# Gathering each expert's rows in transposed form straight from x1, in a one-core MoE block

## The chip, the core and the metric

The kernel runs on one core of one Trainium2 chip. The metric is the device time of one execution in microseconds (us). Before the change it is 1140.57 us, the median of three runs (1139.09, 1140.57 and 1141.27).

## What is computed

One residual block on 256 tokens of width 1024, all in float32. A first part (projections, sparse attention, a pooling mixer, an output projection) gives `x1`. The part that matters here is the second one, a mixture of 32 experts of which each token uses 4:

```python
h2 = rmsnorm(x1, ffn_norm_g)                 # x1 * rsqrt(mean(x1^2) + eps) * g
logits = h2 @ router_w + router_b
topv, topi = top_k(logits, 4);  w = softmax(topv)
for e in range(32):
    gu   = h2 @ w1[e] + b1[e]                # 1024 -> 2048
    gate = min(gu[:, :1024], 7);  lin = clip(gu[:, 1024:], -7, 7)
    act  = (lin + 1) * gate * sigmoid(1.702 * gate)
    out += combine[:, e] * (act @ w2[e] + b2[e])
x = x1 + out
```

The weights of one expert are 12 MB (w1 8 MB, w2 4 MB); all 32 experts have 384 MB, and each is read once.

## The kernel before, in words

**Storage.** Expert weights stream through a ring of ten 2 MB slots. An expert has four chunks of w1 and two of w2, in the order w1(0), w1(1), w2(0), w1(2), w2(1) and so on. SyncE issues all these loads in one queue; a load waits until TensorE has used the chunk that lay in its slot ten chunks earlier. TensorE waits for the chunk that it is about to use.

**Tokens of an expert.** Only the tokens that chose expert e are computed, in up to 64 slots. A 0/1 matrix `pick` (256 tokens x 64 slots, as two tiles of 128 x 64) says which token stands in which slot; VectorE builds it (`build_pick`, L346). `put` is the same with the routing weight in it, for the way back.

**Getting the rows.** `gather` (L275) multiplies `pick` with the normalized rows `xn` (x1 times the inverse root mean square, made by VectorE at L825). `pick` is the stationary operand, 64 columns wide, so two such matmuls stand side by side in the array, one for each half of the 1024 columns of `xn`; the moving operand is 512 wide. A float32 matmul is two instructions in the trace, so a gather is 8 instructions of `128*64 128x512`. The result is rows by columns, in the bank `ps_gather`. ScalarE copies it to SBUF (`rows_out`, L654), TensorE transposes it in four 128 x 128 pieces (`transpose_rows`, L291), and VectorE multiplies the transposed rows with the norm's gain on the way to `hTe` (`rowsT_out`, L360). `hTe` is the stationary operand of the first GEMM, `up` (L314), also 64 columns wide.

For expert 0 alone the rows are made another way, by `gather_first` (L284): blocks of 128 columns of `xn` (every second column, from a step of two) are the stationary operand, 128 columns wide, and `pick` moves, 64 wide. The result is transposed already. This is 16 matmuls, 32 instructions of `128*128 128x64`.

**Order on TensorE.** It is written out by hand. The loop over e issues: `up(e+1)` (64 instructions, L314), the gather of expert e+2, `down(e)` (32, L329), the transposes of expert e+1's activations (L320), the row transposes of expert e+2 (L291), then a wait for `out_ok` (ScalarE's copy of the result of `down(e)`, L670), `scatter` (8, L338), the transposes of `put` (L296), and the bias rows of the next expert (8, L304). Once, at e = 16, four matmuls (L1146) add `x1` to the output banks.

**Order on the other engines.** VectorE, per expert: four instructions of the gated unit (L870 to L878), `bias_pick`, L360, the next `pick` and `put`. ScalarE, per expert: sigmoid, row copy (L654), result copy (L670), activation copy (L658), `putT` copy (L666).

In the trace's names, `128*64 128x512` is a matmul whose stationary operand has 128 rows and 64 columns and whose moving operand has 128 partitions of 512. `every(ap, step, j)` takes each step-th column of a block.

Of the kernel before, what the change touches and what calls it, by code (L numbers as in the profile page):

```python
# [20 lines left out]
ALU = mybir.AluOpType  # L21
# [3 lines left out]
P = 128  # L25
BANK = 512
# [10 lines left out]
SLOTS = 64  # L37
# [3 lines left out]
def block_kernel(nc, x, attn_norm_g, w_in, q_norm_g, k_norm_g, pool_w, pool_b, pool_scale,  # L41
                 w_branch_attn, w_branch_pool, w_out, ffn_norm_g, router_w, router_b,
                 expert_w1, expert_b1, expert_w2, expert_b2, out):
    _, T, D = x.shape
# [35 lines left out]
    with ExitStack() as ctx:  # L80
# [3 lines left out]
        def sem(name):  # L84
            return ctx.enter_context(nc.semaphore(name))
# [5 lines left out]
        def scratch(slot, at, size):  # L91
# [32 lines left out]
        hTe, act_e, gate_e, sig_e, lin_e, actT_e = (work[:, i] for i in range(6))  # L124
        out_e, rows_e = work[:, 6], work[:, 7]
        g2_rows = work[0:KD // W1_ROWS, 7, 0:W1_ROWS * P]
# [62 lines left out]

        pick_ok, gathered, hTe_ok, gemm1, gate_ok, sig_ok, half_ok, glu_ok = (  # L190
            sem(n) for n in "pick_ok gathered hTe_ok gemm1 gate_ok sig_ok half_ok glu_ok".split())
        put_ok, put_ps, put_sb, actT_ps, actT_sb, gemm2, out_ok, lin_ok, rows_ok, rowsT_ps, scattered = (
            sem(n) for n in "put_ok put_ps put_sb actT_ps actT_sb gemm2 out_ok lin_ok rows_ok rowsT_ps scattered".split())
        acc_done = sem("acc_done")

        f_w, f_pick, f_ps, f_hT, f_g1, f_gate, f_sig, f_lin, f_half, f_glu, f_actT, f_actTs, f_g2, f_out, f_ids, f_rows, f_rowsT = (
            sem("f_" + n) for n in "w pick ps hT g1 gate sig lin half glu actT actTs g2 out ids rows rowsT".split())

# [73 lines left out]
        def gather(pe, tt):  # L272

            for half in range(2):
                mm = pe.matmul(ps_gather[SLOTS * half:SLOTS * (half + 1), :], pick[:, tt, :],  # L275
                               xn[:, tt, half * BANK:(half + 1) * BANK], start=(tt == 0), stop=(tt == TT - 1))
            return mm

        def gather_first(pe, tt):


            for k in range(KD):
                at = (k % 4) * P + (k // 4) * SLOTS
                mm = pe.matmul(ps_gather[:, at:at + SLOTS], every(xn[:, tt, :], W1_ROWS, k), pick[:, tt, :],  # L284
                               start=(tt == 0 and k == 0), stop=(tt == TT - 1), skip_group_check=True)
            return mm

        def transpose_rows(pe):

            for j in range(4):  # L290
                mm = pe.transpose(ps_gather[:, j * P:(j + 1) * P], every(rows_e, W1_ROWS, j), ident[:, :])  # L291
            return mm
# [51 lines left out]
        def build_pick(ids, e):  # L344
            for tt in range(TT):
                last = nc.vector.tensor_scalar(pick[:, tt, :], ids[:, 0:SLOTS], place[:, tt, bass.ds(e, 1)], None, ALU.is_equal)  # L346
            return last
# [152 lines left out]
        def _(act):  # L500
# [150 lines left out]

            def rows_out(e):
                act.wait_ge(gathered, e)
                nc.scalar.copy(rows_e, ps_gather[:, :]).then_inc(rows_ok, 1)  # L654

            def actT_out(e):
# [16 lines left out]
            putT_out(0)  # L673
            rows_out(1)
            actT_out(0)
            for e in range(E - 1):
                sigmoid_gate(e + 1)
                if e + 2 < E:
                    rows_out(e + 2)
                out_out(e)  # L680
                actT_out(e + 1)
                putT_out(e + 1)
# [4 lines left out]
            with act.If(most_reg > FIRST_SLOTS):  # L687
                with act.Fori(0, PASSES * E) as n:
                    act.wait_ge(f_ps, n + 1)
                    nc.scalar.copy(putT[:, :], ps_out[:, 0:T])  # L690
                    nc.scalar.copy(rows_e, ps_gather[:, :]).then_inc(f_rows, 1)
# [13 lines left out]
        def _(dve):  # L705
# [104 lines left out]
            def choose(tt):  # L810
# [13 lines left out]
                nc.vector.tensor_scalar(rsum[:, tt, 0:1], rt8[:, tt, 0:1], -1.0, None, ALU.mult).then_inc(s["rt_top"], 1)  # L824
                nc.vector.tensor_scalar(xn[:, tt, :], xs[:, tt, :], rstd, None, ALU.mult)  # L825

# [100 lines left out]
        def _(pe):  # L927
# [258 lines left out]
            pe.wait_ge(s["first_pick"], 1)  # L1186
            gather_first(pe, 0)
            project_out(1, hi_b, bank[0][:, 0:BANK // 2], range(7, 8))
# [13 lines left out]
            pe.wait_ge(s["first_pick"], 2)  # L1202
            gather_first(pe, 1).then_inc(rowsT_ps, 1)
            add_x1(1)
# [49 lines left out]
            def transpose_rows_expert(e):  # L1254
                pe.wait_ge(rows_ok, e)
                transpose_rows(pe).then_inc(rowsT_ps, 1)

# [10 lines left out]
            transpose_act_expert(0)  # L1268
            transpose_rows_expert(1)
            for e in range(E - 1):  # L1270
# [23 lines left out]
            with pe.If(most_reg > FIRST_SLOTS):  # L1294
                with pe.Fori(0, PASSES * E) as n:
                    pe.wait_ge(f_pick, n + 1)
                    transpose_put(pe)
                    for tt in range(TT):
                        mm = gather(pe, tt)
                    mm.then_inc(f_ps, 1)  # L1300
                    pe.wait_ge(f_rows, n + 1)
                    transpose_rows(pe).then_inc(f_rowsT, 1)
                    pe.wait_ge(f_hT, n + 1)
# [40 lines left out]
```

## Time and profile before

| | |
|---|---|
| median of three runs | 1140.57 us |
| the profiled execution's own time | 1139.39 us |
| its span, first to last instruction | 1137.7 us |
| TensorE matmul busy | 1083.0 us, 95% |
| TensorE weight loads busy | 423.5 us, 37% |
| VectorE / ScalarE busy | 195.9 us, 17% / 139.7 us, 12% |
| read from HBM | 431.14 MB, 380 GB/s over the span |
| chain that ended last | 64% TensorE, 35% DMA |

The busy shares are means over two parts: some 220 us of attention and routing, and then the loop over the experts. Matmuls are pipelined and their ends are modelled, so a stretch in which TensorE is busy throughout is not proof that it is at its peak; what it waits for has to be read from the waits and from the loads of stationary operands (PEld), which are instructions of their own.

### The profile page before, as it was taken

Reading aid. Unit: us, or ns where it says so; the run is one execution under the profiler, and the core shown is the slowest. Engines: PE = TensorE matmul, PEld = TensorE weight load, DVE = VectorE, ACT = ScalarE, POOL = GpSimd, SP = SyncE. Lnnn points to the kernel's source line nnn. Section 1 sums busy time; section 2 is a strip of 40 time slices with the busy share of each in tenths; the row PEclk is TensorE's granted clock in tenths of the full one; section 3 lists DMA queues with packets and bytes.
Section 4 is the critical chain, followed back from the end, with each engine's and each line's share of the span. In section 5 each row is a group of like instructions: output and inputs, shape, how many; then the busy total and the mean of one; then the engine's idle time right before and its main releaser. Section 6 shows DMA issues by size and latency. Waiting matters only on the chain.

```text
span 1137.7 us, 11181 instructions
## 1 busy us (share of the span) xinstructions
PE 1083.0 (95%) x4926; PEld 423.5 (37%) x4926; DVE 195.9 (17%) x499; ACT 139.7 (12%) x285; POOL 14.9 (1%) x34
## 2 busy tenths in 40 slices
PE   7999999999999999999999989999999999999996
PEld 5474544733333333333333333333323333333332
DVE  1630011311211111111111111111111111111111
ACT  2114111201100001010000000000000000000001
POOL 0004000000000000000000000000000000000000
PEclk9999999999999999999999999999999999999999
DMA  9824526699999999999999999999999999999995
GB/s 346 322 105 148 220 75 262 273 424 429 427 429 425 429 427 428 427 428 429 426 429 427 428 427 429 427 427 428 427 428 429 427 428 427 429 426 429 427 428 217
DMA packets 41954, 432.94 MB, mean 381 GB/s; under 512 B 4252, under 2 KB 5808, under 8 KB 17328
## 3 DMA queue, kind: packets, MB, share of 16 engines
q1 hardware_dynamic: 40272, 431.26, 90.6%
q10 hardware_dynamic: 1632, 0.95, 0.3%
q8 instruction: 40, 0.66, 0.2%
q14 instruction: 10, 0.08, 0.0%
HBM read 431.14 MB, written 1.05 MB: 380 GB/s over the span
## 4 chain that ended last, share of the span: by engine, by line
PE 64%; DMA 35%; DVE 1%; ACT 0%; issue 0%; DVEq 0%; ACTq 0%
DMA ring<-in_expert_w_dram 34%; PE bank L314 23%; PE bank L329 11%; PE bank L956 9%; PE bank L338 4%; PE bank L1112 2%; PE bank L1092 2%; PE bank L304 2%; PE bank L275 2%; PE bank L320 1%; PE bank L1017 1%; PE bank L291 1%; PE bank L296 1%; PE bank L946 1%; PE bank L1039 0%; PE bank L284 0%
## 5 line engine op out<-in xcount | busy, mean ns | idle before, releaser
L314 PE MATMUL bank<-ring,work 128*64 128x512 f32 x2048 | 450.5, 595 | 19.0 <-DMA ring<-in_expert_w_dram 19.0
L314 PEld LDWEIGHTS bank<-ring,work 128*64 128x64 f32 x2048 | 142.3, 137 | 324.9 <-issue 280.2
L329 PE MATMUL bank<-ring,work 128*64 128x512 f32 x1024 | 229.5, 594 | 19.5 <-DMA ring<-in_expert_w_dram 19.0
L329 PEld LDWEIGHTS bank<-ring,work 128*64 128x64 f32 x1024 | 72.2, 137 | 170.9 <-issue 135.2
L870 DVE TENSOR_SCALAR work<-bank 128x512 f32<-128x512 f32 x32 | 22.1, 692 | 480.0 <-PE bank L314 480.0
L956 PE MATMUL bank<-ring 128*128 128x512 f32 x224 | 98.5, 594 | 0.0
L650 ACT ACTIVATE work<-work 128x512 f32<-128x512 f32 x32 | 20.2, 630 | 515.8 <-DVE work L870 515.8
L338 PE MATMUL bank<-work,putT 64*128 64x512 f32 x256 | 63.6, 615 | 0.8 <-ACT work L670 0.8
L360 DVE TENSOR_TENSOR work<-bank,vecs 128x512 f32<-128x512 f32 x32 | 22.1, 692 | 228.3 <-PE bank L291 227.2
L956 PEld LDWEIGHTS bank<-ring 128*128 128x128 f32 x224 | 41.8, 190 | 48.4 <-issue 48.2
L275 PE MATMUL bank<-xn,pick 128*64 128x512 f32 x248 | 58.6, 593 | 0.0
L670 ACT COPY work<-bank 128x512 f32<-128x512 f32 x32 | 18.8, 587 | 220.3 <-PE bank L329 220.3
L304 PE MATMUL bank<-b_rows,bias_pick 32*64 32x512 f32 x256 | 34.8, 612 | 0.7 <-DVE logit L816 0.4
L275 PEld LDWEIGHTS bank<-xn,pick 128*64 128x64 f32 x248 | 17.6, 137 | 35.2 <-issue 35.2
L338 PEld LDWEIGHTS bank<-work,putT 64*128 64x128 f32 x256 | 22.1, 186 | 21.1 <-issue 17.5
L1112 PE MATMUL bank<-ring,xn 128*128 128x512 f32 (+1 forms) x80 | 28.6, 508 | 0.0
L320 PEld LDWEIGHTS bank<-ident,work 128*128 128x128 f32 x128 | 17.9, 209 | 26.5 <-issue 25.1
L351 DVE TENSOR_SCALAR put<-slot_id,place,weight 128x128 f32<-128x128 f32 x64 | 19.3, 344 | 38.5 <-PE bank L296 38.5
L320 PE MATMUL bank<-ident,work 128*128 128x128 f32 x128 | 24.0, 310 | 0.5 <-DVE work L878 0.5
L874 DVE SCALAR_TENSOR_TENSOR work<-work 128x512 f32<-128x512 f32 x32 | 22.2, 693 | 3.3
L878 DVE TENSOR_TENSOR work<-work 128x512 f32<-128x512 f32 x32 | 22.2, 692 | 1.1
L871 DVE TENSOR_SCALAR work<-bank 128x512 f32<-128x512 f32 x32 | 21.8, 681 | 0.0
(179 smaller groups left out, 443.5 us busy)
## 6 DMA issues: line engine op xcount, KB each, us to landing
ring<-in_expert_w_dram SPq DMA_DIRECT2D x191, 2048.0 KB, 42.1
ring<-in_w_in_dram SPq DMA_DIRECT2D x8, 2048.0 KB, 19.7
ring<-in_w_out_dram SPq DMA_DIRECT2D x2, 2048.0 KB, 7.8
ring<-in_w_branch_attn_dram SPq DMA_DIRECT2D x1, 2048.0 KB, 8.2
ring<-in_w_branch_pool_dram SPq DMA_DIRECT2D x1, 2048.0 KB, 7.6
ring<-in_w_in_dram SPq DMA_DIRECT2D x1, 1296.0 KB, 7.8
xs<-in_x_dram SPq DMA_DIRECT2D x2, 512.0 KB, 4.2
ring<-in_expert_w_dram SPq DMA_DIRECT2D x1, 1024.0 KB, 42.8
```

Source lines behind the costliest of these rows:

```text
L275: mm = pe.matmul(ps_gather[SLOTS * half:SLOTS * (half + 1), :], pick[:, tt, :], xn[:, tt, half * BANK:(half + 1) * BANK], start=(tt == 0), ...
L304: mm = pe.matmul(dst, bias_pick[rows, :], b1_rows[rows, :], start=first, stop=not first, skip_group_check=True)
L314: mm = pe.matmul(dst, hTe[:, at:at + SLOTS], w[:, col:col + BANK], start=(k == 0 and not bias_first), stop=(k == KD - 1 and bias_first), s ...
L320: mm = pe.transpose(ps_gate[:, j * P:(j + 1) * P], every(act_e, W2_ROWS, j), ident[:, :])
L329: mm = pe.matmul(ps_out[SLOTS * half:SLOTS * (half + 1), :], actT_e[:, at:at + SLOTS], w[:, col:col + BANK], start=(k == 0), stop=(k == KD ...
L338: mm = pe.matmul(acc[2 * tt + half][:, :], putT[rows, tt * P:(tt + 1) * P], out_e[rows, :], start=False, stop=True, skip_group_check=True)
L360: return nc.vector.tensor_tensor(hTe.rearrange("p (j h n) -> p j h n", j=4, h=2), ps_gather[:, :].rearrange("p (j h n) -> p j h n", j=4, h ...
L874: nc.vector.scalar_tensor_tensor(out=lin_e, in0=lin_e, scalar=1.0, in1=gate_e, op0=ALU.add, op1=ALU.mult).then_inc(half_ok, 1)
L878: nc.vector.tensor_tensor(act_e, lin_e, sig_e, ALU.mult).then_inc(glu_ok, 1)
L956: mm = pe.matmul(dst, hT[:, k, tt * P:(tt + 1) * P], w[:, k, :], start=(k == 0), stop=(k == KD - 1))
L1092: mm = pe.matmul(bank[2 + 2 * (j % 2) + n][:, :], src[:, k, tt * P:(tt + 1) * P], w[:, k, half * BANK:(half + 1) * BANK], start=(k == 0), ...
L1112: mm = pe.matmul(ps, mergedT[tt][:, k, :], w[:, k % 4, cols], start=(k == 0), stop=(k == KD - 1))
```

## The change

Every expert is gathered as expert 0 was. `gather` takes the body of `gather_first`, with `xs` (which holds x1) in place of `xn`; the inverse root mean square goes into `pick`, whose instruction gets a second scalar operand. The multiply that made `xn`, ScalarE's row copy and TensorE's row transposes go. VectorE's L360 waits for the gather itself. The order of what is left stays; the overflow loop at the end, which is not entered here, is changed likewise.

```diff
         def gather(pe, tt):
-            for half in range(2):
-                mm = pe.matmul(ps_gather[SLOTS * half:SLOTS * (half + 1), :], pick[:, tt, :],
-                               xn[:, tt, half * BANK:(half + 1) * BANK], start=(tt == 0), stop=(tt == TT - 1))
-            return mm
-        def gather_first(pe, tt):
             for k in range(KD):
                 at = (k % 4) * P + (k // 4) * SLOTS
-                mm = pe.matmul(ps_gather[:, at:at + SLOTS], every(xn[:, tt, :], W1_ROWS, k), pick[:, tt, :],
+                mm = pe.matmul(ps_gather[:, at:at + SLOTS], every(xs[:, tt, :], W1_ROWS, k), pick[:, tt, :],
                                start=(tt == 0 and k == 0), stop=(tt == TT - 1), skip_group_check=True)
             return mm
-        def transpose_rows(pe):
-            for j in range(4):
-                mm = pe.transpose(ps_gather[:, j * P:(j + 1) * P], every(rows_e, W1_ROWS, j), ident[:, :])
...
         def build_pick(ids, e):
-                last = nc.vector.tensor_scalar(pick[:, tt, :], ids[:, 0:SLOTS], place[:, tt, bass.ds(e, 1)], None, ALU.is_equal)
+                last = nc.vector.tensor_scalar(pick[:, tt, :], ids[:, 0:SLOTS], place[:, tt, bass.ds(e, 1)],
+                                               stats[:, 1, 2 * tt + 1:2 * tt + 2], ALU.is_equal, ALU.mult)
...
-            def rows_out(e):
-                act.wait_ge(gathered, e)
-                nc.scalar.copy(rows_e, ps_gather[:, :]).then_inc(rows_ok, 1)
...
-                nc.vector.tensor_scalar(xn[:, tt, :], xs[:, tt, :], rstd, None, ALU.mult)
...
-                nc.vector.tensor_scalar(pick[:, tt, :], slot_id[:, 0:SLOTS], place[:, tt, 0:1], None, ALU.is_equal).then_inc(s["first_pick"], 1)
+                nc.vector.tensor_scalar(pick[:, tt, :], slot_id[:, 0:SLOTS], place[:, tt, 0:1],
+                                        stats[:, 1, 2 * tt + 1:2 * tt + 2], ALU.is_equal, ALU.mult).then_inc(s["first_pick"], 1)
...
             def gather_expert(e):
                 pe.wait_ge(pick_ok, e)
                 for tt in range(TT):
                     mm = gather(pe, tt)
-                mm.then_inc(gathered, 1)
+                mm.then_inc(rowsT_ps, 1)
...
             for e in range(E - 1):
                 up_expert(e + 1)
...
                 transpose_act_expert(e + 1)
                 if e + 2 < E:
-                    transpose_rows_expert(e + 2)
                     pe.wait_ge(out_ok, e + 1)
                     scatter(pe)
```

## Rows read from the trace of the kernel before

**Rows 1.** The page's slices: DMA busy tenths and GB/s.

```profile
DMA  9824526699999999999999999999999999999995
GB/s 346 322 105 148 220 75 262 273 424 429 427 429 425 429 427 428 427 428 429 426 429 427 428 427 429 427 427 428 427 428 429 427 428 427 429 426 429 427 428 217
```

**Rows 2.** Windows: us; busy PE, PEld, DVE, ACT, POOL; PEclk, DMA share, GB/s.

```profile
296.34:323.26 26.92, 26.92 (x132) 9.51 (x134) 4.40 (x10) 2.76 (x5) 0.00 (x0) 1.00 1.01 427
946.90:1005.82 58.92, 54.75 (x262) 18.66 (x264) 8.80 (x20) 5.52 (x10) 0.00 (x0) 1.00 1.01 428
```

**Rows 3.** Waits: engine and line, what it waited for, total us, times, longest.

```profile
PE bank L329 <- DMA ring<-in_expert_w_dram: 19.0, 19, 1.3
PE bank L314 <- DMA ring<-in_expert_w_dram: 19.0, 18, 2.1
```

**Rows 4.** Timeline of one early turn: start us, us, engine, line; idle before.

```profile
336.12 0.14 PEld L314 LDWEIGHTS bank<-ring,work 128*64 128x64 f32 x2 [0.29 <-issue]
336.55 0.14 PEld L275 LDWEIGHTS bank<-xn,pick 128*64 128x64 f32 x2 [0.29 <-issue]
...
338.27 0.14 PEld L329 LDWEIGHTS bank<-ring,work 128*64 128x64 f32 x2 [0.29 <-issue]
...
339.13 0.14 PEld L329 LDWEIGHTS bank<-ring,work 128*64 128x64 f32 x2 [0.29 <-issue]
...
345.66 0.56 PEld L320 LDWEIGHTS bank<-ident,work 128*128 128x128 f32 x4 [0.81 <-issue]
...
345.78 0.59 ACT L670 COPY work<-bank 128x512 f32<-128x512 f32 x1 [6.28 <-PE bank L329]
346.13 0.57 PEld L291 LDWEIGHTS bank<-ident,work 128*128 128x128 f32 x4
...
346.82 0.30 PEld L338 LDWEIGHTS bank<-work,putT 64*128 64x128 f32 x4
...
350.12 0.20 PEld L314 LDWEIGHTS bank<-ring,work 128*64 128x64 f32 x4 [0.81 <-issue]
...
350.61 0.14 PEld L314 LDWEIGHTS bank<-ring,work 128*64 128x64 f32 x2 [0.29 <-issue]
```

**Rows 5.** Timeline: matmuls of attention, then the second transposed gather of expert 0.

```profile
130.65 3.54 PEld L1039 LDWEIGHTS bank<-work,ring 128*128 128x128 f32 x31 [0.24 <-issue]
...
218.84 1.96 PEld L284 LDWEIGHTS bank<-pick,xn 128*128 128x128 f32 x16 [0.69 <-DVE pick L843]
...
220.72 0.30 PEld L1146 LDWEIGHTS bank<-xs,ident 128*128 128x128 f32 x2
```

**Rows 6.** Timeline: full-width transposes, then the half-width gather of expert 1.

```profile
235.84 0.25 PEld L296 LDWEIGHTS bank<-ident,put 128*128 128x128 f32 x2
...
236.25 0.20 PEld L275 LDWEIGHTS bank<-xn,pick 128*64 128x64 f32 x4 [0.17 <-issue]
```

**Rows 7.** Timeline: from the activation transposes of expert 0 to `up(1)`.

```profile
238.66 0.56 PEld L320 LDWEIGHTS bank<-ident,work 128*128 128x128 f32 x4 [1.35 <-DVE work L878]
...
241.19 0.20 PEld L314 LDWEIGHTS bank<-ring,work 128*64 128x64 f32 x4 [0.81 <-DVE work L360]
```

**Rows 8.** Timeline: VectorE around the multiply that makes `xn`.

```profile
217.40 0.74 DVE L825 TENSOR_SCALAR xn<-xs,stats 128x1024 f32<-128x1024 f32 x1
...
218.31 0.19 DVE L840 SCALAR_TENSOR_TENSOR place<-bank,chosen 128x32 f32<-128x32 f32 x1 [0.16 <-PE bank L1133]
```

**Rows 9.** Timeline: the last result copy and the scatter that waits for it.

```profile
1129.64 0.59 ACT L670 COPY work<-bank 128x512 f32<-128x512 f32 x1 [3.16 <-PE bank L329]
1130.34 0.33 PEld L338 LDWEIGHTS bank<-work,putT 64*128 64x128 f32 x4 [1.63 <-issue]
```

**Rows 10.** Timeline: `up(31)`, and the activation transposes of expert 31.

```profile
1094.11 0.20 PEld L314 LDWEIGHTS bank<-ring,work 128*64 128x64 f32 x4 [0.81 <-issue]
...
1119.01 0.56 PEld L320 LDWEIGHTS bank<-ident,work 128*128 128x128 f32 x4 [0.81 <-issue]
```

**Rows 11.** Timeline: `x1` added to the output banks, once.

```profile
709.28 1.88 PE L1146 MATMUL bank<-xs,ident 128*128 128x512 f32 x4
```

More of the change, by code:

```diff
@@ L124, in block_kernel @@
         hTe, act_e, gate_e, sig_e, lin_e, actT_e = (work[:, i] for i in range(6))
-        out_e, rows_e = work[:, 6], work[:, 7]
+        out_e = work[:, 6]
         g2_rows = work[0:KD // W1_ROWS, 7, 0:W1_ROWS * P]
@@ L188, in block_kernel @@
         dve_step, act_step, pool_step = sem("dve_step"), sem("act_step"), sem("pool_step")
[L190 to L193, printed above, removed]
+        pick_ok, hTe_ok, gemm1, gate_ok, sig_ok, half_ok, glu_ok = (
+            sem(n) for n in "pick_ok hTe_ok gemm1 gate_ok sig_ok half_ok glu_ok".split())
+        put_ok, put_ps, put_sb, actT_ps, actT_sb, gemm2, out_ok, lin_ok, rowsT_ps, scattered = (
+            sem(n) for n in "put_ok put_ps put_sb actT_ps actT_sb gemm2 out_ok lin_ok rowsT_ps scattered".split())
         acc_done = sem("acc_done")
-        f_w, f_pick, f_ps, f_hT, f_g1, f_gate, f_sig, f_lin, f_half, f_glu, f_actT, f_actTs, f_g2, f_out, f_ids, f_rows, f_rowsT = (
-            sem("f_" + n) for n in "w pick ps hT g1 gate sig lin half glu actT actTs g2 out ids rows rowsT".split())
+        f_w, f_pick, f_ps, f_hT, f_g1, f_gate, f_sig, f_lin, f_half, f_glu, f_actT, f_actTs, f_g2, f_out, f_ids, f_put, f_rowsT = (
+            sem("f_" + n) for n in "w pick ps hT g1 gate sig lin half glu actT actTs g2 out ids put rowsT".split())
         block = ctx.enter_context(nc.Block())
@@ L272, in gather @@
         def gather(pe, tt):
-            for half in range(2):
-                mm = pe.matmul(ps_gather[SLOTS * half:SLOTS * (half + 1), :], pick[:, tt, :],
-                               xn[:, tt, half * BANK:(half + 1) * BANK], start=(tt == 0), stop=(tt == TT - 1))
-            return mm
-        def gather_first(pe, tt):
             for k in range(KD):
                 at = (k % 4) * P + (k // 4) * SLOTS
-                mm = pe.matmul(ps_gather[:, at:at + SLOTS], every(xn[:, tt, :], W1_ROWS, k), pick[:, tt, :],
+                mm = pe.matmul(ps_gather[:, at:at + SLOTS], every(xs[:, tt, :], W1_ROWS, k), pick[:, tt, :],
                                start=(tt == 0 and k == 0), stop=(tt == TT - 1), skip_group_check=True)
-            return mm
-        def transpose_rows(pe):
-            for j in range(4):
-                mm = pe.transpose(ps_gather[:, j * P:(j + 1) * P], every(rows_e, W1_ROWS, j), ident[:, :])
             return mm
@@ L673, in _ @@
             putT_out(0)
-            rows_out(1)
             actT_out(0)
@@ L677, in _ @@
                 sigmoid_gate(e + 1)
-                if e + 2 < E:
-                    rows_out(e + 2)
                 out_out(e)
@@ L689, in _ @@
                     act.wait_ge(f_ps, n + 1)
-                    nc.scalar.copy(putT[:, :], ps_out[:, 0:T])
-                    nc.scalar.copy(rows_e, ps_gather[:, :]).then_inc(f_rows, 1)
+                    nc.scalar.copy(putT[:, :], ps_out[:, 0:T]).then_inc(f_put, 1)
                     act.wait_ge(f_gate, n + 1)
@@ L1186, in _ @@
             pe.wait_ge(s["first_pick"], 1)
-            gather_first(pe, 0)
+            gather(pe, 0)
             project_out(1, hi_b, bank[0][:, 0:BANK // 2], range(7, 8))
@@ L1202, in _ @@
             pe.wait_ge(s["first_pick"], 2)
-            gather_first(pe, 1).then_inc(rowsT_ps, 1)
+            gather(pe, 1).then_inc(rowsT_ps, 1)
             add_x1(1)
@@ L1252, in transpose_act_expert @@
                 transpose_act(pe).then_inc(actT_ps, 1)
-            def transpose_rows_expert(e):
-                pe.wait_ge(rows_ok, e)
-                transpose_rows(pe).then_inc(rowsT_ps, 1)
             def transpose_put_expert(e):
@@ L1268, in _ @@
             transpose_act_expert(0)
-            transpose_rows_expert(1)
             for e in range(E - 1):
@@ L1296, in _ @@
                     pe.wait_ge(f_pick, n + 1)
-                    transpose_put(pe)
+                    transpose_put(pe).then_inc(f_ps, 1)
                     for tt in range(TT):
                         mm = gather(pe, tt)
-                    mm.then_inc(f_ps, 1)
-                    pe.wait_ge(f_rows, n + 1)
-                    transpose_rows(pe).then_inc(f_rowsT, 1)
+                    mm.then_inc(f_rowsT, 1)
+                    pe.wait_ge(f_put, n + 1)
                     pe.wait_ge(f_hT, n + 1)
```

## The prediction

> **What bounds the kernel now.** I read the page's slices first. From the ninth slice on, about 228 us, the DMA engines are busy throughout and move 425 to 429 GB/s until the last slice [rows 1]: the loop over the experts looks bound by the weights. An expert's 12 MB (12.58 million bytes) takes 12.58 / 0.4275 = 29.4 us at that rate.
>
> The windows say that this is only half of it [rows 2]. A window from one `up` to the next, early in the loop, is 26.92 us with TensorE busy all of it; two late turns take 58.92 us, 29.46 each, with TensorE idle 4.17 us in the two. The clock is 1.00 (2.4 GHz) in both. So in the first turns TensorE is the slower of the two only because the ring was filled ahead of it; it eats that lead by some 2.5 us a turn, and then waits for chunks: 38.0 us in 37 waits [rows 3].
>
> The question is therefore how much room TensorE has over the whole loop. Turns from `up(5)` at 350.12 [rows 4] to `up(31)`: 26 of them at 26.92 us would end at 1050.0, plus 1.9 for the once-added `x1` [rows 11], 1051.9. In truth `up(31)` begins at 1094.11 [rows 10]. That is 42.2 us of room. In the tail there is more: from `up(31)` to the transposes of its activations, 1119.01, are 24.90 us [rows 10]. The same distance without waits is 345.66 − (350.12 − 26.92) = 22.46, less a gather of 338.27 − 336.55 = 1.72 that the last turn has not [rows 4], 20.74. So 4.2 us more. **Room: 46.4 us.** Below that, extra TensorE work disappears in waits for chunks; above it, all of it is time.
>
> **The change, part by part.**
>
> *The gather on TensorE.* Before, the four pairs of half-width matmuls follow `up` and precede `down` with no gap: from the last load of `up` (336.12) to the third pair of `down` (339.13) are 3.01 us [rows 4]. After, I build the same distance:
> - To the first load of the gather: 0.43 in the old beat (336.55 − 336.12), plus a gap. Where half-width work is followed by full-width work, the load sits idle 0.81 us instead of 0.29 at L320 [rows 4], 0.52 more. Together 0.95.
> - 32 instructions with a 128-column load each. The same form, from the same step-of-two reads, is there for expert 0: 16 loads from 218.84 to the next at 220.72, 0.1175 each [rows 5]. 32 of them: 3.76. The moving operand is only 64 wide, so the loads set the beat.
> - Back to half width: two full-width loads and the first half-width one lie 0.41 apart [rows 6], less 2 x 0.1175, 0.17.
> - Into the third pair of `down`, which in the old beat would be 0.86 after the first: after such a break two pairs are loaded at once and the third follows at 0.49, 350.12 to 350.61 [rows 4].
>
> Sum 5.37, against 3.01: **+2.36 us a turn.** The gap is not that of a semaphore wait: the loads at 336.55 and 338.27 stand behind such waits too (`pick_ok`, `actT_sb`), keep the tile's shape, and show 0.29 [rows 4].
>
> The Trainium skill, TensorEngine Tiling (Array Packing), Key Properties, says that a change of tiling mode drains TensorE. The trace agrees: 0.81 against 0.29 us [rows 4]. The same page, When to Use Tiling, advises to swap the operands and tile the columns where the moving side is at most 64 wide. The kernel before does that, and the change undoes it: 1.72 us of four pairs [rows 4] become 3.76.
>
> *The row transposes.* They stand between the activation transposes (345.66, four in 0.47) and the scatter (346.82): 0.69 us with the switch [rows 4]. Not all comes back. They also cover ScalarE's copy of the result of `down`, which starts at 345.78 [rows 4] and which the scatter needs. At the end of the kernel a scatter that has nothing in front of it loads 0.70 after that copy starts [rows 9]. So it would start at 346.48, not 346.82: **−0.34 us a turn**, and TensorE shows a new wait for L670. Late next is nothing: the activation copy behind L670 is needed only by the bias rows, behind the scatter and the transposes of `put`.
>
> *Net* +2.02 a turn, for the 30 turns with a gather: +60.6. The bounds: at the low end loads at 0.112 (L1039, (3.54 − 0.19) / 30, contiguous reads [rows 5]), −0.18, and no gaps at the switches (0.52 + 0.17 − 0.37), −0.32, make 1.52; at the high end the transposes give back nothing, 2.36.
>
> *The first turn.* The gather of expert 1 begins behind the transposes of `put`, without a switch, at 235.84 + 0.24 = 236.08, and ends at 239.84; the activation transposes, which began at 238.66 when VectorE was ready [rows 7], are 1.2 later, and so is `up(1)`: VectorE's L360 starts when the gather ends and takes no longer than the copy and bias rows beside it. **+1.2.**
>
> *What costs nothing.* The multiply for `xn` (0.74 [rows 8]) lies in the wait for TensorE's placing matmuls, which ends 0.17 us after it; it gives nothing, twice. Were that cover gone, at most 1.5 us earlier. The second scalar of `pick` is VectorE work, 4.40 us busy in a turn of 26.92 [rows 2]. ScalarE's row copy goes from an engine busy 2.76 us a turn. VectorE's L360 moves ahead by some 7 us, under `down`; its result is needed by the next `up`, so the wait that moves blocks only the next `pick` and `put`, needed a turn later. No DMA is added or moved; loads are issued later, as TensorE frees slots later.
>
> **Sum.** Extra TensorE work 60.6 + 1.2 = 61.8, room 46.4, so +15.4 on the profiled execution's 1139.4: **1154.8 us**. Its time is 1.2 below the median of the runs, and its span 1.7 below its time; both are kept. In a formula: 1139.4 + 30 (x − 1.507), x the net cost of a turn. A turn is then 28.94 us, still under the 29.4 of the weights, but the lead of the ring lasts to the end.
>
> **Rivals.**
> - *The weights stay the bound* (not slower). If x is at most 1.507, all of it goes into the old waits for chunks and the time stays 1139.4. That is the point from which it decides; both low bounds at once, 1.52, give 1139.8, no change that could be measured. For it: the DMA slices, full from 228 us on [rows 1], and that a busy TensorE is a modelled figure. Against it: each of the two bounds is against the nearest row. 7 in 100.
> - *No gap at a switch.* x = 1.70: 1145.2. For it: the gap is seen before transposes and `up` [rows 4, 10], not yet before such a gather. Against it: the loads above that wait for a semaphore without a gap. 8 in 100.
> - *Cheaper loads*, as L1039's: x = 1.84, 1149.4. Against it: reads with a step of two. 7 in 100. The Trainium skill, TensorE: Matmul & The Clock Gate, LDWEIGHTS, has columns / 1.2 ns, 107 ns here, so an estimate by it is x = 1.67 and 1144.3. The trace differs: 117.5 ns for this form, 112 at best [rows 5].
> - *The transposes give nothing back*, the scatter waiting longer for ScalarE: x = 2.36, 1165. 6 in 100.
> - *Faster by over 0.2%* would need the stream of weights to start some 2.3 us earlier; the multiply for `xn` could give at most 1.5. 2 in 100.
>
> My forecast has the other 70.
>
> **How the numbers follow.** The range reaches from *no gap* less the 1.2 by which the profiled execution and the median differ, 1144, to x = 2.22, about 1161, two thirds of the way to the case in which nothing comes back. That leaves out the unchanged and faster cases and *nothing back*, 15 in 100, and a few more for what I have not thought of. 0.2%, 2.3 us, is about what a measurement of this kernel can tell from no change: slower 0.89, same 0.08, faster 0.03.
>
> **What would show it.** TensorE's waits for expert chunks (38.0 us) are all but gone. A turn takes 28.9 us early and late alike. The gather's loads have a beat of 0.1175 and a gap in front. The scatter waits for L670 some 0.1 us a turn. The DMA slices stay at 9, but the stream ends some 30 us before the kernel instead of some 15, and loads land sooner after issue, since the queue is shorter. I am wrong if TensorE still waits for chunks late in the loop (x under 1.5), or if a turn early in the loop is not 28.7 to 29.2 us.

## The result and the profile after

The changed kernel takes 1154.05 us, the median of 4 runs (1151.95 to 1155.74), against 1140.68 us for the kernel before, run beside it. The ratio is 1.0114, with a 95% interval from 1.0100 to 1.0127: slower by 13.4 us. The profiled execution took 1151.95 us, with a span of 1150.2 us.

The page of the kernel after: the DMA slices, the chain that ended last (its shares by engine), and the expert loads (how many, their size, median us from issue to landing).

```profile
span 1150.2 us, 12388 instructions
...
DMA  9823517799999999999999999999999999999991
GB/s 348 322 95 145 219 73 291 274 413 419 424 430 427 428 427 428 428 427 426 428 427 428 427 427 428 427 428 427 427 428 428 426 428 428 428 428 427 427 415 75
...
PE 99%; DMA 0%; ACT 0%; DVE 0%; issue 0%; DVEq 0%; ACTq 0%
...
ring<-in_expert_w_dram SPq DMA_DIRECT2D x191, 2048.0 KB, 19.8
```

The chain was 64% TensorE and 35% DMA before; now no load of expert weights is on it. The slices of the DMA engines look much the same as in [rows 1] but for the last one: 75 GB/s instead of 217. The end of the kernel has moved by 13 us; the end of the stream of weights has hardly moved, so the stream is done longer before the kernel ends. A load lands 19.8 us after its issue; before, the same row of the page said 42.1. It is issued later, since TensorE frees slots later, into a shorter queue.

The waits of TensorE after (line, what it waited for; us in total, times, longest), all of 0.5 us or more:

```profile
PE bank L915 <- DVE xn L693: 3.5, 1, 3.5
PE bank L910 <- DMA pick<-in_attn_norm_g_dram: 3.4, 1, 3.4
PE bank L926 <- issue: 1.3, 1, 1.3
PE bank L325 <- ACT work L654: 0.8, 1, 0.8
PE bank L291 <- ACT work L642: 0.8, 1, 0.8
PE bank L277 <- DVE pick L822: 0.6, 1, 0.6
PE bank L316 <- ACT work L642: 0.5, 1, 0.5
```

The 37 waits for chunks of [rows 3], 38.0 us, are gone. Two windows of the kernel after, one turn early and one late (columns as in [rows 2]):

```profile
301.19:330.06 28.87, 28.86 (x152) 12.21 (x154) 4.51 (x10) 2.17 (x4) 0.00 (x0) 1.00 1.01 425
...
1053.61:1082.48 28.87, 28.86 (x152) 12.21 (x154) 4.52 (x10) 2.17 (x4) 0.00 (x0) 1.00 1.01 427
```

They are equal, 28.87 us with TensorE busy throughout; before, the early turn took 26.92 and the late ones 29.46. This is what it looks like when the bound passes from a stream to an engine: the turn no longer depends on where in the loop it stands.

The timeline of one turn after, weight loads, with the copies that they wait for (L301 is `up`, L277 the gather, L316 `down`, L307 the activation transposes, L325 the scatter, L654 the copy of the result; L348 is the gain):

```profile
342.92 0.14 PEld L301 LDWEIGHTS bank<-ring,work 128*64 128x64 f32 x2 [0.28 <-issue]
343.87 3.85 PEld L277 LDWEIGHTS bank<-pick,xs 128*128 128x128 f32 x32 [0.81 <-issue]
347.79 0.20 PEld L316 LDWEIGHTS bank<-ring,work 128*64 128x64 f32 x4
347.89 0.69 DVE L348 TENSOR_TENSOR work<-bank,vecs 128x512 f32<-128x512 f32 x1 [0.99 <-PE bank L277]
348.27 0.14 PEld L316 LDWEIGHTS bank<-ring,work 128*64 128x64 f32 x2 [0.29 <-issue]
...
354.80 0.56 PEld L307 LDWEIGHTS bank<-ident,work 128*128 128x128 f32 x4 [0.81 <-issue]
354.92 0.58 ACT L654 COPY work<-bank 128x512 f32<-128x512 f32 x1 [9.57 <-PE bank L316]
355.56 0.30 PEld L325 LDWEIGHTS bank<-work,putT 64*128 64x128 f32 x4 [0.20 <-ACT work L654]
```

From the last pair of `up` (342.92) to the third pair of `down` (348.27) are 5.35 us; the same distance was 3.01 in [rows 4]. The gap in front of the gather is there, 0.81 us, and the 32 loads have a beat of (3.85 − 0.20) / 31 = 0.118 us. The scatter now waits for ScalarE's copy, 0.20 us.

### The profile page after: what moved, and what is told of

Read it like the earlier page. It is cut to its first block, busy times and chain, and to the rows that moved or that the text cites. A ratio compares the mean times of both kernels' runs of the same rounds, so it can differ in the third digit from the quotient of the medians.

```text
span 1150.2 us, 12388 instructions
## 1 busy us (share of the span) xinstructions
PE 1134.0 (99%) x5546; PEld 510.5 (44%) x5546; DVE 198.2 (17%) x497; ACT 121.4 (11%) x254; POOL 14.9 (1%) x34
## 3 DMA queue, kind: packets, MB, share of 16 engines
HBM read 431.14 MB, written 1.05 MB: 376 GB/s over the span
## 4 chain that ended last, share of the span: by engine, by line
PE 99%; DMA 0%; ACT 0%; DVE 0%; issue 0%; DVEq 0%; ACTq 0%
PE bank L301 39%; PE bank L316 20%; PE bank L277 11%; PE bank L936 8%; PE bank L325 6%; PE bank L291 3%; PE bank L1092 2%; PE bank L1072 2%; PE bank L307 2%; PE bank L997 1%; PE bank L283 1%; PE bank L926 1%; PE bank L1019 0%; DMA xs<-in_x_dram 0%; PE bank L1126 0%; PE bank L929 0%
## 5 line engine op out<-in xcount | busy, mean ns | idle before, releaser
L301 PE MATMUL bank<-ring,work 128*64 128x512 f32 x2048 | 446.5, 594 | 0.0
L301 PEld LDWEIGHTS bank<-ring,work 128*64 128x64 f32 x2048 | 144.2, 137 | 300.0 <-issue 299.2
L316 PE MATMUL bank<-ring,work 128*64 128x512 f32 x1024 | 227.0, 595 | 0.5 <-ACT work L642 0.5
L277 PEld LDWEIGHTS bank<-pick,xs 128*128 128x128 f32 x1024 | 123.2, 196 | 25.1 <-issue 24.3
L316 PEld LDWEIGHTS bank<-ring,work 128*64 128x64 f32 x1024 | 70.7, 137 | 131.4 <-issue 128.7
L277 PE MATMUL bank<-pick,xs 128*128 128x64 f32 x1024 | 127.5, 283 | 0.6 <-DVE pick L822 0.6
L325 PE MATMUL bank<-work,putT 64*128 64x512 f32 x256 | 63.6, 615 | 0.9 <-ACT work L654 0.8
L654 ACT COPY work<-bank 128x512 f32<-128x512 f32 x32 | 18.7, 585 | 297.0 <-PE bank L316 297.0
L325 PEld LDWEIGHTS bank<-work,putT 64*128 64x128 f32 x256 | 22.1, 186 | 23.3 <-issue 17.5
L307 PEld LDWEIGHTS bank<-ident,work 128*128 128x128 f32 x128 | 17.9, 210 | 25.2 <-issue 25.2
L348 DVE TENSOR_TENSOR work<-bank,vecs 128x512 f32<-128x512 f32 x32 | 22.1, 692 | 33.2 <-PE bank L277 33.2
L307 PE MATMUL bank<-ident,work 128*128 128x128 f32 x128 | 23.9, 309 | 0.0
## 6 DMA issues: line engine op xcount, KB each, us to landing
ring<-in_expert_w_dram SPq DMA_DIRECT2D x191, 2048.0 KB, 19.8
```

What stands on the lines that cost most here:

```text
L277: mm = pe.matmul(ps_gather[:, at:at + SLOTS], every(xs[:, tt, :], W1_ROWS, k), pick[:, tt, :], start=(tt == 0 and k == 0), stop=(tt == TT ...
L301: mm = pe.matmul(dst, hTe[:, at:at + SLOTS], w[:, col:col + BANK], start=(k == 0 and not bias_first), stop=(k == KD - 1 and bias_first), s ...
L307: mm = pe.transpose(ps_gate[:, j * P:(j + 1) * P], every(act_e, W2_ROWS, j), ident[:, :])
L316: mm = pe.matmul(ps_out[SLOTS * half:SLOTS * (half + 1), :], actT_e[:, at:at + SLOTS], w[:, col:col + BANK], start=(k == 0), stop=(k == KD ...
L325: mm = pe.matmul(acc[2 * tt + half][:, :], putT[rows, tt * P:(tt + 1) * P], out_e[rows, :], start=False, stop=True, skip_group_check=True)
L348: return nc.vector.tensor_tensor(hTe.rearrange("p (j h n) -> p j h n", j=4, h=2), ps_gather[:, :].rearrange("p (j h n) -> p j h n", j=4, h ...
```

## The experiments

The main theory (A) is the prediction's: TensorE had 46.4 us of room, the new gather costs 2 us a turn because its 128-column loads follow each other every 0.118 us, and what does not fit in the room is time. The rival (B), in several forms, is that the time comes from the new waits, the switches of shape, or the added VectorE operand. Each kernel was timed in five rounds against the kernel before, whose medians lay between 1140.96 and 1141.44 us.

### Is the room 46.4 us? One or two extra gather tiles on the kernel before

```diff
                 pe.wait_ge(pick_ok, e)
+                for _ in range(1):          # second kernel: range(2)
+                    for half in range(2):
+                        pe.matmul(ps_gather[SLOTS * half:SLOTS * (half + 1), :], pick[:, 0, :],
+                                  xn[:, 0, half * BANK:(half + 1) * BANK], start=True, stop=True)
                 for tt in range(TT):
                     mm = gather(pe, tt)
```

One extra tile. Expected: 

> The kernel before, with one more tile of the old half-width gather issued in each turn (4 instructions, 0.86 us, overwritten by the real gather). Theory (TensorE has 46.4 us of room, 1.51 us in each of 30 turns, and only what exceeds it is time): 0.86 us a turn disappears, ratio to before 1.000 (within 0.002), TensorE's waits for expert chunks fall from 38 us to some 15, a turn early in the loop is 27.8 us. Rival (the time of the changed kernel came from something in the new form, and TensorE work as such is always time because it is on the chain): 30 times 0.86 is 26 us, ratio 1.023.

Two extra tiles. Expected: 

> The kernel before, with two more tiles of the old half-width gather in each turn (8 instructions, 1.72 us, overwritten by the real gather); no operand, buffer or wait of the changed kernel in it. Theory: 30 x (1.72 - 1.51) = 6.3 us over before, ratio 1.0055 (1.003 to 1.008), a turn is 28.64 us early and late alike, waits for chunks nearly gone. Rival (the stream of weights stays the bound, and the changed kernel lost its time through its own waits): ratio 1.000, waits for chunks late in the loop remain.

Measured: with one, 1141.25 us, ratio 1.0003 [0.9990, 1.0016]; with two, 1145.8 us, 1.0055 [1.0036, 1.0073]. The waits of TensorE with one extra tile:

```profile
PE bank L314 <- DMA ring<-in_expert_w_dram: 11.6, 10, 2.5
PE bank L329 <- DMA ring<-in_expert_w_dram: 2.5, 2, 1.3
```

26 us of extra work have turned 38.0 us of waits into 14.1 and cost nothing that could be measured; twice as much has used up the room, and the rest is time. With two, the chain late in the loop holds no wait for a chunk:

```profile
990.60 13.88 PE bank L314 x64
...
1019.25 13.88 PE bank L314 x64
```

A turn is 28.65 us, 26.92 + 2 x 0.86, and 30 x 1.72 = 51.6 exceeds 46.4 by 5.2 us, against 4.8 measured (the interval goes from 4.1 to 8.3; the expectation, which charged 1.2 us of the room to the first turn, said 6.3). Neither kernel has a changed form of the gather, so this is the room alone.

### The added operand and the multiply for `xn`, alone

```diff
-                mm = pe.matmul(..., xn[:, tt, half * BANK:(half + 1) * BANK], ...)
+                mm = pe.matmul(..., xs[:, tt, half * BANK:(half + 1) * BANK], ...)
...
-                last = nc.vector.tensor_scalar(pick[:, tt, :], ids[:, 0:SLOTS], place[...], None, ALU.is_equal)
+                last = nc.vector.tensor_scalar(pick[:, tt, :], ids[:, 0:SLOTS], place[...], rstd, ALU.is_equal, ALU.mult)
...
-                nc.vector.tensor_scalar(xn[:, tt, :], xs[:, tt, :], rstd, None, ALU.mult)
```

Expected: 

> The kernel before with one part of the change alone: the inverse root mean square goes into pick and the gather reads x1, but in the old half-width form with row copy and row transposes; the multiply for xn is gone. All theories: no change, ratio 1.000 (within 0.002), a turn of 26.92 us; where the multiply for xn was on the path to the first expert, up to 1.5 us would be gained (ratio 0.9987).

Measured: 1140.89 us, 0.9999 [0.9990, 1.0008]. This part of the change neither costs nor gives anything that could be measured. The multiply lay in a wait: in the kernel after, VectorE waits for TensorE's placing matmuls where the multiply was, 0.82 us instead of 0.16 in [rows 8].

```profile
218.21 0.19 DVE L819 SCALAR_TENSOR_TENSOR place<-bank,chosen 128x32 f32<-128x32 f32 x1 [0.82 <-PE bank L1113]
```

### The same gather in another place

```diff
                 up_expert(e + 1)
-                if e + 2 < E:
-                    gather_expert(e + 2)
                 down_expert(e)
                 transpose_act_expert(e + 1)
                 if e + 2 < E:
+                    gather_expert(e + 2)
                     pe.wait_ge(out_ok, e + 1)
```

Expected: 

> The changed kernel with the gather moved from between the two GEMMs to behind the activation transposes, where the array is at full width already and where it covers ScalarE's copy. Theory (32 loads at 0.118 us are the bulk, two switches of width and the bare copy wait are the rest): from the last load of the first GEMM to the third pair of the second 1.29 us (5.35 in the changed kernel), from the transposes to the scatter 0.47 + 3.77 + 0.22 = 4.46 (0.76), so a turn costs 26.92 + 1.58 = 28.50 us, and the time is 30 x (1.58 - 1.51) + 1.1 in the first turn, some 3 us over before: ratio 1.003 (1.000 to 1.005). Rival 1 (switches cost nothing, the gap is that of a semaphore wait): a turn falls only by the copy wait of 0.2 us, to 28.7, ratio 1.007 or more. Rival 2 (rows that come later make the next first GEMM wait for VectorE): a new wait for the row multiply shows, ratio 1.01 or more.

Measured: 1145.19 us, 1.0038 [1.0022, 1.0054]. The timeline of its weight loads:

```profile
353.04 0.56 PEld L307 LDWEIGHTS bank<-ident,work 128*128 128x128 f32 x4 [0.81 <-issue]
353.51 3.86 PEld L277 LDWEIGHTS bank<-pick,xs 128*128 128x128 f32 x32
357.43 0.30 PEld L325 LDWEIGHTS bank<-work,putT 64*128 64x128 f32 x4
```

Behind the transposes, which have the same shape, the gather begins without a gap, and it covers the copy that the scatter needs. From the transposes to the scatter without the gather's 3.92 us are 0.47 instead of 0.76: 0.29 is what the wait for the copy cost. What the gather cost at its old place beside its loads, a gap in front and a change of shape behind, is 5.35 − 5.21 = 0.14, where 5.21 is 3.92 and the 1.29 that are left of 3.01 without the old gather. Together 0.43; the turn went from 28.87 to 28.45 (`up` begins at 303.84 and again at 332.29). The first rival falls with the turn, which would be 28.7 by it, and the second since no wait for the row multiply appears. By the medians two thirds of the loss are back by moving one line, with every load as slow as before. 30 x 0.42 = 12.6 us is more than the 8.9 between 1154.05 and 1145.19. Part of the difference is waits for chunks, which return (2.4 us); and in the profiled execution the clock fell ahead of the loop, as told at the end (`up(0)` at 224.08 instead of 221.78). Its mean granted clock is 0.997; six of the nine executions show such a mean, 0.996 or 0.997, against 7 of the 26 of the kernel before. The three others took 1141.42, 1142.26 and 1144.34 us.

### Neighbouring columns in place of every second one

```diff
-                mm = pe.matmul(ps_gather[:, at:at + SLOTS], every(xs[:, tt, :], W1_ROWS, k), pick[:, tt, :],
+                mm = pe.matmul(ps_gather[:, at:at + SLOTS], xs[:, tt, k * P:(k + 1) * P], pick[:, tt, :],
```

Expected: 

> The changed kernel with the gather's stationary blocks read as 128 neighbouring columns of x1 instead of every second of 256 (the columns of the gathered rows then stand in another order than the weights want, so the output is another one; all sizes and counts are the same). Theory A (the beat of 0.1179 us has to do with the step of two, and would be the 0.112 us of attention's loads): 32 loads take 3.58 us, a turn 28.68 us instead of 28.87, and the time is 5.7 us below the changed kernel's, ratio to before 1.006. Theory B (the beat goes by the number of columns alone): no change, a beat of 0.118, a turn of 28.87 us, ratio 1.011.

Measured: 1147.75 us, 1.0062 [1.0048, 1.0075]. (This kernel leaves out the order of the columns that the weights want; only its time is read.) The timeline:

```profile
344.51 3.65 PEld L277 LDWEIGHTS bank<-pick,xs 128*128 128x128 f32 x32 [0.81 <-issue]
348.23 0.20 PEld L316 LDWEIGHTS bank<-ring,work 128*64 128x64 f32 x4
```

The beat is (3.65 − 0.20) / 31 = 0.111 us, and the next load starts after 3.72 instead of 3.92. The step of two costs 0.0065 us a load, 0.20 a turn, 6 us of the 13.4. (30 x 0.20 = 6.0; the medians differ by 6.3.) The Trainium skill, TensorE: Matmul & The Clock Gate, LDWEIGHTS, gives a load's time as its columns / 1.2 in ns, which makes an estimate of 107 ns for 128 columns; the 111 ns of this trace with neighbouring columns come near it, the 118 with a step less so.

### Two 64-column loads in place of one of 128

```diff
-                mm = pe.matmul(ps_gather[:, at:at + SLOTS], every(xs[:, tt, :], W1_ROWS, k), pick[:, tt, :],
+                for h in range(2):
+                    mm = pe.matmul(ps_gather[SLOTS * h:SLOTS * (h + 1), at:at + SLOTS],
+                                   every(xs[:, tt, :], W1_ROWS, k)[:, SLOTS * h:SLOTS * (h + 1)], pick[:, tt, :],
```

Expected: 

> The changed kernel with each 128-column block of x1 loaded as two 64-column stationary operands side by side in the array (64 instructions of half width in place of 32 of full width). Theory A (the cost is in loading 128 columns one block after another and in switching width; two half-width loads go side by side): 32 pairs at some 0.06 us are 1.9 us, no gaps, so a turn costs 26.92 + 1.9 - 1.72 - 0.4 = 26.7 us, TensorE waits for chunks again, ratio to before 1.000 (within 0.002). Theory B (loads are serial per column): 64 loads at 0.06 us are 3.8 us, no gaps, a turn is 28.6 us, ratio 1.004 to 1.006. Theory C (an instruction costs the same 0.118 us whatever its width): 7.5 us, a turn of 32.3 us, ratio 1.09 or so.

Measured: 1142.13 us, 1.0011 [0.9999, 1.0023]. The timeline, a turn of the windows, and the waits for chunks:

```profile
283.12 1.95 PEld L278 LDWEIGHTS bank<-pick,xs 128*64 128x64 f32 x62 [0.28 <-issue]
284.99 0.20 PEld L318 LDWEIGHTS bank<-ring,work 128*64 128x64 f32 x4
```

```profile
296.14:322.86 26.72, 26.71 (x184) 10.37 (x186) 4.43 (x10) 2.17 (x4) 0.00 (x0) 1.00 1.01 428
```

```profile
PE bank L303 <- DMA ring<-in_expert_w_dram: 23.6, 18, 2.7
PE bank L318 <- DMA ring<-in_expert_w_dram: 17.4, 19, 2.2
```

62 of the 64 loads take 284.99 − 283.12 = 1.87 us, 0.060 a pair. Their records last 0.139 us each in the mean, so they overlap, as theory A has it. The gap of a switch is gone, though the gather waits for the same semaphore as before: the 0.81 us went with the shape. With the first pair the gather takes 2.29 us instead of 3.92, though it has twice as many loads. The idea of the change, no row copy and no row transposes, is kept, and the turn is 0.2 us shorter than before. But the time is not: what TensorE gains goes into longer waits for chunks, 41.0 us. The same kernel thus shows both halves of the argument. The Trainium skill, TensorEngine Tiling (Array Packing), When to Use Tiling, advises, where the moving operand is at most 64 wide, to swap the operands and tile the columns. The kernel before has that form, worth 1.95 us a turn against the changed one; here the columns are tiled without the swap, and that is worth 28.87 − 26.72 = 2.15 us a turn.

### One megabyte less in the stream

In these kernels the second half of w2(1) of expert 30 is loaded ahead of the loop, into the memory that `xn` had, and its ring chunk is half as long.

```diff
+            sp.dma_start(spare, w2_dram(E - 2, W2_CHUNKS - 1)[:, 2 * D:4 * D]).then_inc(spare_in, 16)
...
+                    if (e, c) == (E - 2, W2_CHUNKS - 1):
+                        down(pe, chunk_slot(n), c, range(0, 2))
+                        pe.wait_ge(spare_in, 16)
+                        mm = down(pe, spare, c, range(2, 4), 2)
+                        continue
```

On the changed kernel. Expected: 

> The changed kernel with the same 1 MB taken from the stream of weights. Theory (TensorE sets the end of the changed kernel, the stream has some 20 us to spare): no change, ratio to before 1.011 (1.009 to 1.013). Rival (the changed kernel still waits for weights somewhere that the waits don't show): 2 us less, ratio 1.009 or below.

On the kernel before, with the inverse root mean square in `pick`. Expected: 

> The kernel before with the inverse root mean square in pick (old half-width gather, row copy and row transposes kept, no multiply for xn), and with 1 MB of w2 of expert 30 loaded into the free memory of xn while the DMA engines are idle before the first expert. Theory (the stream of weights sets the end of this form; it gets 1.05 MB ahead, 2.5 us at 427.5 GB/s): the chunks from expert 30's second w2 chunk on land 2.4 us earlier than in the kernel before, ratio 0.998 (0.9968 to 0.999). Rival (the half-width kernel gained nothing from this because the end does not follow the stream): ratio 1.000.

With the 64-column gather. Expected: 

> The kernel with half-width transposed gathers, and with 1 MB of the weights (the last two rows of the second w2 chunk of expert 30) loaded into the memory of xn, which the change has left unused, while the DMA engines are idle before the first expert. Theory (with the gather off TensorE's back the stream of weights sets the end, and it ends earlier by what is taken from it, as far as idle DMA time takes it up, some 2 us of 225 to 229): 2 us below the half-width kernel, ratio to before 0.998 (0.996 to 1.000). Rival (the end is set by TensorE or by the tail): no gain, ratio 1.001.

Measured: on the changed kernel 1154.13 us, 1.0113 [1.0098, 1.0128], no change against 1.0114: the stream does not set its end. On the other two 1140.81 us, 0.9992 [0.9981, 1.0003], and 1141.22 us, 1.0005 [0.9993, 1.0018]: the expected 2.4 and 2 us did not come. (The last lies 0.9 us below the 64-column kernel without the megabyte, 1142.13, inside the noise.) A part of the reason is in the tail. The timeline of TensorE in the kernel before:

```profile
1110.62 3.65 PE L329 MATMUL bank<-ring,work 128*64 128x512 f32 x16 [1.33 <-DMA ring<-in_expert_w_dram]
1115.43 3.65 PE L329 MATMUL bank<-ring,work 128*64 128x512 f32 x16 [1.16 <-DMA ring<-in_expert_w_dram]
1119.01 0.75 PE L320 MATMUL bank<-ident,work 128*128 128x128 f32 x4
```

and in the kernel with the megabyte ahead:

```profile
1114.36 5.37 PE L331 MATMUL bank<-ring,work 128*64 128x512 f32 x24 [1.35 <-DMA ring<-in_expert_w_dram]
1119.53 1.92 PE L331 MATMUL bank<-xn,work 128*64 128x512 f32 x8
1121.38 0.75 PE L322 MATMUL bank<-ident,work 128*128 128x128 f32 x4
```

The last wait is gone, but the chunk before it was waited for as well, and only 8.39 − 7.02 = 1.37 us lie between the two bounds. And this chunk came 3.74 us later. 2.08 of that is the start of the loop in this execution (`up(0)` at 223.93 instead of 221.85, by the chains). The other 1.66 I put down to the megabyte, which takes 1.05 / 0.4275 = 2.45 us wherever it stands in the queue, and of which the idle time of the DMA engines hid only a part: in the 8 us behind the start of `up(0)`, in which the ring is full and the stream pauses, their busy share is 0.75 and 0.91 (222 to 226 and 226 to 230 us) in the kernel before and 0.97 twice (224 to 228 and 228 to 232) here, so that some 1.1 us of idle time were taken up. By this reading, which no run tests by itself, loading ahead mostly moved the bytes in time and saved little. No kernel here is measurably faster than the one before.

### What extra TensorE instructions cost

The kernel with 64-column loads lies 0.0011 above the kernel before, with an interval that just holds no change, though its turn is shorter. Three kernels ask whether the number of instructions costs something, all made from the one with the inverse root mean square in `pick`.

```diff
+                for _ in range(10):         # third kernel: range(5)
+                    for half in range(2):
+                        pe.matmul(ps_gather[SLOTS * half:SLOTS * (half + 1), 0:1], pick[:, 0, :],
+                                  xs[:, 0, 0:1], start=True, stop=True)
```

Twenty tiny matmuls a turn. Expected: 

> The kernel before with the inverse root mean square in pick, and in each turn 20 more matmuls of one moving column and a half-width load (80 more TensorE instructions, some 1.2 us, overwritten by the real gather), about as many instructions as the half-width kernel. Theory A (TensorE's room alone counts, and 1.2 us is inside 1.51): ratio 1.000, chunks of late experts land when they do in the kernel before. Theory B (fetching instructions takes DMA time from the stream of weights: the half-width kernel had an extra 1.2 to 1.5 us between landings every 178 us, the kernel before every 236 us): such steps every 180 us, one more of them by the end, ratio 1.001, and landings late in the loop 1.2 to 2.8 us later than in the kernel before.

The same TensorE time in four matmuls, 512 and 192 wide. Expected: 

> Before with the inverse root mean square in the pick matrix, and in each turn two extra pairs of half-width matmuls in front of the gather, 512 and 192 wide: about 0.86 + 0.32 = 1.18 us of TensorE a turn, the same as the twenty tiny matmuls took, in 16 instructions instead of 80; what they write is overwritten. Theory A (the 3.8 us that the tiny matmuls cost come from the number of TensorE instructions): turn 28.10 us, 30 x 1.18 = 35.4 us lie inside the room of 46.4, ratio 1.000 (below 1.0015), waits for chunks about 11 us. Theory B (they come from TensorE time: the room is not all usable, some of it lies behind the last chunks): ratio 1.003, as with the tiny ones.

Ten tiny matmuls. Expected: 

> Half of the tiny matmuls: ten in each turn, 40 instructions, about 0.59 us of TensorE, 18 us over the loop, far inside the room. Theory A (number of instructions): half of 1.0029, about 1.0015. Theory B (TensorE time near the room): 1.000, since one extra half-width tile of 0.86 us a turn gave 1.0003.

Measured: 1144.88 us, 1.0029 [1.0017, 1.0042]; 1142.97 us, 1.0012 [1.0000, 1.0025]; 1142.79 us, 1.0009 [0.9997, 1.0022]. The turns with twenty and with four, in the windows of the two kernels:

```profile
301.51:329.61 28.10, 28.10 (x172) 10.69 (x174) 4.52 (x10) 2.76 (x5) 0.00 (x0) 1.00 1.00 427
```

```profile
359.07:387.19 28.12, 28.12 (x141) 10.09 (x142) 4.52 (x10) 2.76 (x5) 0.00 (x0) 1.00 1.01 428
```

TensorE's time is the same within 0.02 us, and both keep waits for chunks (11.2 and 9.1 us), so by the room neither should cost anything. The twenty cost 3.8 us, more than both theories gave. The four come out at 1.5 us, but the two intervals overlap from 1.0017 to 1.0025, and the ten do not separate the theories either. The traces add a stretch that does not depend on when the loop starts: from SyncE's first load in the loop to the start of the last chunk that TensorE waits for are 889.95 us in the kernel before (225.48 to 1115.43; 889.71 in the one with the inverse root mean square in `pick`), 891.20 with four, 891.28 with ten, 892.52 with 64-column loads and 893.43 with twenty. At the same TensorE time the stream took 2.2 us longer with twenty than with four. The DMA queue that the profile calls `q8 instruction` moved 40, 42, 45, 53 and 50 packets in these five (40 in the parent kernel too); the 0.16 MB that twenty add to the 0.66 MB are 0.4 us at 427.5 GB/s, so their bytes alone do not account for it. That instructions cost the stream something is therefore likely, not shown, since each figure is from one execution, and by what way stays open.

## Why the prediction was right

1154.8 us was forecast and 1154.05 measured, with the sign, the mechanism and nearly every term. That the two lie within 0.75 us is in part luck. The forecast added 15.4 us to the time of the profiled execution, 1139.4, which lies 1.3 below the median of the kernel before; between the medians the change cost 13.4. The 2.0 us too many and the 1.3 too few nearly cancel. Term by term:

- **The room, 46.4 us.** Right: extra tiles of 25.8 us vanished in it, 51.6 us came out with 4.8 left over.
- **The gather's stretch, +2.36 us.** 5.35 − 3.01 = 2.34. The gap was 0.95 as built, the loads and the way back 3.92 instead of 3.93, the third pair of `down` 0.48 behind the first instead of 0.49. Rows of other places ([rows 5] and [rows 6]) were good prices for the new one.
- **The transposes give back 0.34.** This was the one term that was mis-sized: 0.40. From the activation transposes to the scatter are 0.76 instead of 1.16. The wait for the copy took the place of the transposes, as forecast, but the scatter's first load came 0.64 us after the copy's start, not 0.70 as in the tail [rows 9]. It is only 0.06, but it counts 30 times: 1.8 of the 2.0 us.
- **The turn, 28.94.** 28.87 early and late alike, so x = 1.95 instead of 2.02.
- **The first turn, +1.2.** `up(1)` at 242.30 instead of 241.19, 1.1.
- **What costs nothing.** The multiply and the second scalar: 0.9999. The new wait of L348 for the gather took VectorE nothing that is needed: it ends at 348.58, 10 us before the next `up`, and TensorE has no wait for it.
- **The tail, 4.2.** From `up(31)` to its activation transposes 1132.03 − 1111.28 = 20.75, forecast 20.74:

```profile
1111.28 0.20 PEld L301 LDWEIGHTS bank<-ring,work 128*64 128x64 f32 x4 [0.81 <-issue]
...
1132.03 0.56 PEld L307 LDWEIGHTS bank<-ident,work 128*128 128x128 f32 x4 [0.81 <-issue]
```

With the measured x and first turn the prediction's formula gives 1139.4 + 30 x (1.95 − 1.507) − 0.1 = 1152.6, 13.2 more than before; the profiled execution took 1151.95, and the medians differ by 13.4.

Of the signs, two were a little off: the scatter waits 0.20 us for the copy, not 0.1, and the stream ends some 26 us before the kernel, not 30. In the windows of the kernel after, the DMA share, 0.92 in the 5 us before, falls to half between 1121 and 1126 us:

```profile
1121.00:1126.00 5.00, 5.00 (x26) 1.65 (x24) 0.72 (x2) 0.00 (x0) 0.00 (x0) 1.00 0.48 201
```

Of the rivals, *no gap at a switch* fell with the 0.81 us, *the transposes give nothing back* with 0.76 instead of 1.16, and *the weights stay the bound* with the waits for chunks that are gone. *Cheaper loads* was the nearest to the truth in another way: with neighbouring columns the beat is 0.111, and that kernel took 1147.75 us, against the 1149.4 of the rival. *Faster by over 0.2%* had only the multiply for `xn` to build on, which gave nothing (0.9999).

## What to carry to other kernels

Before counting what a change saves, measure how much room the second engine has below the stream that bounds the kernel: instructions repeated on purpose show it in two runs, and here the change cost time because it spent 60 us where 46 were free. Where a small moving operand makes loads of the stationary one set the beat, split them into column tiles that load side by side, keep the shape of the neighbours, and place work of another shape next to work of its own. And shortening a stream's last chunk is worth at most the distance to the bound behind it, which here was the chunk before, 1.37 us away.

## What the runs showed of the hardware

- A load of 128 float32 columns costs 0.118 us with a step of two and 0.111 without; two loads of 64 columns side by side cost 0.060 together.
- In five of the fourteen profiled executions the granted clock falls just ahead of the loop, in four of them to 0.50, the level of 1.2 GHz. One is that of the kernel with one extra tile, whose windows are these:

```profile
214.00:218.00 4.00, 3.58 (x26) 2.17 (x25) 1.88 (x11) 2.73 (x6) 0.00 (x0) 1.00 0.85 274
218.00:222.00 4.00, 3.43 (x19) 3.32 (x19) 1.71 (x9) 1.49 (x2) 0.00 (x0) 0.65 1.04 440
222.00:226.00 4.00, 4.00 (x9) 1.29 (x10) 2.35 (x9) 0.00 (x0) 0.00 (x0) 0.50 0.79 336
```

  TensorE was busy 3.58 of the 4 us from 214 to 218, exactly as in the profiled execution of the kernel before, in which the clock stayed at 1.00. The gather of expert 0 took 3.52 us instead of 2.10, and `up(0)` began at 224.26 instead of 221.78. This is a part of the spread of a few us between the runs of one kernel. Another part comes earlier, at a granted clock of 1.00: the projection's first 32 matmuls took 7.14 us in the profiled execution of the kernel before, 8.97 in that with the megabyte ahead and 9.15 in that with twenty tiny matmuls, so that `up(0)` began at 223.86 and 223.98. What makes that difference stays open.
- The clock also fell inside the loop, behind some of the long waits for a chunk. The next 16 matmuls took 5.35 us instead of 3.65 behind waits of 2.23 and 2.70 us (64-column loads), 2.25 (the megabyte ahead of the kernel before), 2.44 (the megabyte with 64-column loads) and 2.45 (one extra tile); behind 2.10 us in the kernel before and 2.37 us in the one with the inverse root mean square in `pick` they took 3.65. So a wait for the stream cost TensorE 1.7 us more than its own length in five of these seven cases; its length alone does not tell them apart.
